# A hybrid decoder block: the next tile's input stage is woven into the output projection

## The diff under test

The input stage and the final stage become generators. After a tile's gates, the weights of the next tile's first units and the x of its first two subtiles are requested, and then the two stages alternate: one subtile of the output projection, one subtile of the next tile's input stage. The residual x gets a place of its own in `t1sz`, and the squares' discarded output goes to `y2` in place of `xs`. Apart from that, q and k are copied out of PSUM by VectorE and no longer by ScalarE.

```diff
-    def phase_X(tok0):
+    def gen_X(tok0):
+        def load(sub):
+            r0 = tok0 + sub * 128
+            dma("sp", xt[:, sub % 2, :], x_d[r0:r0 + 128, :], (), [("xt", sub % 2)], ("xt", sub % 2))
+
+        load(0)
+        load(1)
+        yield
         for sub in range(NSUB):
             slot = sub % 2
-            r0 = tok0 + sub * 128
-            dma("sp", xt[:, slot, :], x_d[r0:r0 + 128, :], (), [("xt", slot)], ("xt", slot))
             act(xs[:], xt[:, slot, :], AF.Square, [("xt", slot)], ["xs", ("ss", sub)],
...
             act(xs[:], xt[:, slot, :], AF.Copy, [("xt", slot), ("rstd", sub)], ["xs"],
                 scale=rstd[:, sub:sub + 1])
+            if sub + 2 < NSUB:
+                load(sub + 2)
             b = nb()
...
+            yield
...
-                act(qT[:, e2, :], bank(b_q), AF.Copy, [("ps", b_q)], [("qT", e2)])
+                cp("dve", qT[:, e2, :], bank(b_q), [("ps", b_q)], [("qT", e2)])
...
-                act(kT[:, e2, :], bank(b_k), AF.Copy, [("ps", b_k)], [("kT", e2)], scale=1.0 / 16.0)
+                ts("dve", kT[:, e2, :], bank(b_k), 1.0 / 16.0, None, ALU.mult, None, [("ps", b_k)], [("kT", e2)])
...
-    def phase_F(tile, tok0):
+    def gen_F(tile, tok0):
...
         s_o = [load_hu(HU_WO + q) for q in range(4)]
+        yield
         for sub in range(NSUB):
...
-                act(xs[:, 0:512], bank(bo[hf]), AF.Square, [("ps", bo[hf])], ["xs", ("ss2", osl, hf)],
+                act(y2[:], bank(bo[hf]), AF.Square, [("ps", bo[hf])], ["y2", ("ss2", osl, hf)],
                     accum=ss2[:, osl, hf:hf + 1])
...
-            dma("sp", xt[:, osl, :], x_d[r0:r0 + 128, :], (), [("xt", osl)], ("xt", osl))
+            xr = t1sz[:, 0:2, :].rearrange("p a t -> p (a t)")
+            xrk = [("t1", 0), ("t1", 1)]
+            dma("sp", xr, x_d[r0:r0 + 128, :], (), xrk, "xr")
...
-            tt("pool", obuf[:], obuf[:], xt[:, osl, :], ALU.add, ["obuf", ("xt", osl)], ["obuf"])
+            tt("pool", obuf[:], obuf[:], xr, ALU.add, ["obuf"] + xrk, ["obuf"])
             dma("sp", out_d[r0:r0 + 128, :], obuf[:], ["obuf"], [("out", tile, sub)], ("st", 0))
+            yield
...
+        gF = gen_F(tile, tok0)
+        next(gF)
+        if tile + 1 < NT_ALL:
+            preR = (load_hu(HU_RX), load_hu(HU_RZ))
+            preM = (load_hu(HU_MX), load_hu(HU_MZ), load_hu(HU_MO))
+            gX = gen_X(tile_tok0(tile + 1))
+            next(gX)
+            for _ in gF:
+                next(gX, None)
+            for _ in gX:
+                pass
```

More of the change, by code:

```diff
@@ L730, in phase_F, with tile_tok0 @@
                     [("ps", bo[hf]), ("rs2", osl), "gpost_bc"], ["obuf"])
-            tt("pool", obuf[:], obuf[:], xt[:, osl, :], ALU.add, ["obuf", ("xt", osl)], ["obuf"])
+            tt("pool", obuf[:], obuf[:], xr, ALU.add, ["obuf"] + xrk, ["obuf"])
             dma("sp", out_d[r0:r0 + 128, :], obuf[:], ["obuf"], [("out", tile, sub)], ("st", 0))
+            yield
         for q in range(4):
             release(s_o[q])
-    for tile in range(NSEQ * NTILE):
+    NT_ALL = NSEQ * NTILE
+    def tile_tok0(tile):
         seq, tl = divmod(tile, NTILE)
[L738 to L744, removed]
+        return seq * S + tl * T
+    preR = (load_hu(HU_RX), load_hu(HU_RZ))
+    preM = (load_hu(HU_MX), load_hu(HU_MZ), load_hu(HU_MO))
+    for _ in gen_X(tile_tok0(0)):
+        pass
+    for tile in range(NT_ALL):
+        first = tile % NTILE == 0
+        tok0 = tile_tok0(tile)
         gG = gen_G(first)
@@ L767, in build @@
                 pass
[L768 to L771, removed]
+        gF = gen_F(tile, tok0)
+        next(gF)
+        if tile + 1 < NT_ALL:
+            preR = (load_hu(HU_RX), load_hu(HU_RZ))
+            preM = (load_hu(HU_MX), load_hu(HU_MZ), load_hu(HU_MO))
+            gX = gen_X(tile_tok0(tile + 1))
[3 more added lines that the diff above has]
+            for _ in gX:
+                pass
+        else:
+            for _ in gF:
+                pass
     S_.emit(nc, es, [k for k in [("st", 0)] if k in S_.dma_count])
```

## What the kernel has to compute

```python
xn = rms_norm(x, g_pre)
proj = einsum("bsd,de->bse", xn, w_in)          # r_x r_z m_x m_z m_o m_i m_f gate_r gate_m
u = causal_dwconv(r_x, ...)
h_r = rg_lru(u, ...)                            # linear recurrence over the tokens
y_r = h_r * silu(r_z)
c = silu(causal_dwconv(m_x, ...))
q, k, v = headwise(c, w_q), headwise(c, w_k) / 16, headwise(m_x, w_v)
h_m = mlstm_chunkwise(q, k, v, i_pre, logf)     # chunks of 128 tokens, 4 heads of 256
y_m = (norm(sigmoid(m_o) * h_m) * g + skip * c) * silu(m_z)
y = sigmoid(gate_r) * (y_r @ w_branch_r) + sigmoid(gate_m) * (y_m @ w_branch_m)
return x + rms_norm(y @ w_out, g_post)
```

## The kernel as it stood

| | before |
|---|---|
| time, median of 2 runs | 2866.18 us (2864.95 to 2867.4) |
| the profiled execution's time | 2863.71 us |
| its span on the slowest core | 2862.2 us |
| TensorE matmuls busy | 1856.0 us (65%) |
| ScalarE busy | 1181.5 us (41%) |
| VectorE busy | 1043.2 us (36%) |
| GpSimd busy | 409.6 us (14%) |
| chain that ended last, by engine | PE 52%, ACT 20%, DVE 11%, DMA 7%, issue 4%, POOL 4% |

### Profiler output for the unedited kernel

One profiled execution on the slowest core, in us unless ns is written; L12 is line 12 of the kernel. 1 busy time (PEld: TensorE's weight loads), 2 busy tenths in 40 slices (PEclk: granted clock), 3 DMA queues, 4 the chain that ended last, 5 costly groups with the idle time before them and its releaser, 6 DMA issues.

```text
span 2862.2 us, 28817 instructions; the slowest of 8 cores (2845.4 to 2862.2 us)
## 1 busy us (share of the span) xinstructions
PE 1856.0 (65%) x9488; PEld 929.2 (32%) x9488; DVE 1043.2 (36%) x2296; ACT 1181.5 (41%) x2034; POOL 409.6 (14%) x829
## 2 busy tenths in 40 slices
PE   0666847578376783757937569375683767846676
PEld 0333423234232342323423235142341333422333
DVE  1344323343233432444324343234532344214442
ACT  0445315552255522555125552255423644135531
POOL 5111011110111102111021110111001210111101
PEclk9988877888777886888968789688796887968878
DMA  8997232113311234112241112411133111331113
GB/s 136 153 149 117 96 125 74 37 60 103 139 45 37 67 96 147 38 44 67 89 154 42 39 60 90 153 48 48 45 117 134 52 46 51 104 132 52 52 61 109
DMA packets 72760, 243.79 MB, mean 85 GB/s; under 512 B 7592, under 2 KB 7976, under 8 KB 72616
## 3 DMA queue, kind: packets, MB, share of 16 engines
q1 hardware_dynamic: 60488, 218.85, 22.8%
q0 software_dynamic: 12128, 23.09, 7.1%
HBM read 248.22 MB, written 37.75 MB: 100 GB/s over the span
## 4 chain that ended last, share of the span: by engine, by line
PE 52%; ACT 20%; DVE 11%; DMA 7%; issue 4%; POOL 4%; SPq 1%; POOLq 0%; ACTq 0%; DVEq 0%
PE ps L300 50%; DMA s_xt<-x 5%; ACT s_a2s L313 3%; ACT L313 3%; PE ps L303 2%; POOL s_obuf L316 2%; ACT s_a_t L313 2%; ACT s_xs L313 2%; DVE s_hh L328 2%; ACT s_t1sz L313 1%; DMA out<-s_obuf 1%; ACT s_ti L313 1%; ACT s_tr L313 1%; DVE s_xnT L316 1%; DMA wbf<-wbig 1%
## 5 line engine op out<-in xcount | busy, mean ns | idle before, releaser
L300 PE MATMUL ps<-s_xnT,s_ring 128*128 128x512 bf16 x3072 | 829.6, 425 | 17.8 <-DVE s_xnT L316 11.8
L300 PEld LDWEIGHTS ps<-s_xnT,s_ring 128*128 128x128 bf16 x3072 | 321.6, 107 | 457.9 <-issue 195.7
L313 ACT ACTIVATE s_to_<-ps 128x256 f32<-128x256 f32 (+1 forms) x256 | 125.4, 490 | 435.1 <-PE ps L300 434.5
L303 PE MATMUL ps<-s_ident,s_xs 128*128 128x128 bf16 x256 | 32.4, 306 | 403.2 <-ACT s_xs L313 403.2
L316 DVE TENSOR_TENSOR s_smT<-ps,s_maskT 128x128 bf16<-128x128 f32 x128 | 36.6, 286 | 426.4 <-PE ps L300 426.2
L313 ACT ACT_TABLE_LOAD x104 | 133.4, 1283 | 79.2 <-PE ps L300 76.4
L313 ACT ACTIVATE s_xs<-s_xt 128x1024 bf16<-128x1024 f32 x32 | 33.8, 1056 | 311.0 <-DMA s_xt<-x 282.4
L303 PEld LDWEIGHTS ps<-s_ident,s_xs 128*128 128x128 bf16 x256 | 24.8, 137 | 410.7 <-issue 410.7
L325 DVE SCALAR_TENSOR_TENSOR s_Cst<-s_Cst,s_dlt,ps 128x512 f32<-128x512 f32 (+1 forms) x256 | 123.3, 482 | 90.1 <-PE ps L300 69.0
L300 PE MATMUL ps<-s_ring,s_xnT 128*128 128x256 bf16 x1024 | 143.3, 286 | 16.6 <-ACT s_kT L313 6.8
L303 PE MATMUL ps<-s_ident,s_hn 128*128 128x128 bf16 x256 | 45.7, 278 | 145.0 <-ACT s_hn L313 136.0
(11 more groups left out here) (134 smaller groups left out, 3075.5 us busy)
## 6 DMA issues: line engine op xcount, KB each, us to landing
s_ring<-wbf SPq DMA_DIRECT2D x320, 512.0 KB, 3.9
s_xt<-x SPq DMA_DIRECT2D x64, 512.0 KB, 4.4
wbf<-wbig POOLq DMA_DIRECT2D x40, 512.0 KB, 135.4
out<-s_obuf SPq DMA_DIRECT2D x32, 512.0 KB, 2.9
s_gpost_bc<-gpost SPq DMA_DIRECT2D x1, 512.0 KB, 6.3
s_wq<-wqkv POOLq DMA_DIRECT2D x1, 512.0 KB, 44.5
s_wk<-wqkv POOLq DMA_DIRECT2D x1, 512.0 KB, 59.9
s_wv<-wqkv POOLq DMA_DIRECT2D x1, 512.0 KB, 76.0
```

The source lines that it names most:

```text
L300: S_.add("pe", lambda e: e.matmul(out, lhsT, rhs, start=start, stop=stop), reads, writes)
L303: S_.add("pe", lambda e: e.transpose(out, in_, idn), reads, writes)
L313: S_.add("act", lambda e: e.activation(out, in_, func, **kw), reads, writes, multi=accum is not None)
```

## Expected

The prediction took the seven tile boundaries to be bound by one chain of additions, roots, scaling, transposes and projection matmuls. Saving 6.7 us each, 47 us, plus 4 us for q and k, gave 2815 us, range 2780 to 2855.

## Timing with the edit

Change in run time: -2.3%.

| | before | after |
|---|---|---|
| time, median | 2867.73 us (10 runs) | 2801.06 us (11 runs) |
| ratio of the two | | 0.9771, 95% interval 0.9753 to 0.9788 |
| the profiled execution's time | 2863.71 us | 2797.78 us |
| its spans, slowest core and mean of the eight | 2862.2 us, 2851.5 us | 2796.0 us, 2787.4 us |
| boundary, mean of seven and eight cores | 65.3 us | 58.2 us |

"Boundary" is the time from a tile's first projection matmul to the next tile's first mixer matmul, "mixers" from there to the first branch matmul; both are read off TensorE's timelines. Seven boundaries became 49 us shorter, the mixers of seven tiles 12 us and those of the first tile 1 us. That is 62 of the 64 us by which the mean span fell. Three executions of each kernel ran slower, at 2881 to 2960 us; the medians count them, the ratio does not.

A forecast was written before the change was run, and what follows sets the result against it.

The forecast's parts named there:

- The 30.74 us: At a tile boundary, ahead of the input stage: the x load comes late by 30.74 us for ScalarE; the change removes it.
- The rival: At the boundaries, an experiment's theory B: overlap is the gain; without it boundaries take at least 60 to 66 us; no chance given.
- The two chains tied into one: At the boundaries: root behind addition, then scaling, transposes and the next 32 projection matmuls; one round about 12.8 us before clock.
- The boundary's sum: From first addition near 1437.3 us: three rounds, 43 us, last subtile 4.6 us; mixers 6.7 us earlier, 47 us over seven.
- The clock: TensorE in the boundary's rounds: idling some 8 us a round lowers its granted clock; 1.5 us a round added, making 14.3 us.
- The mixers: In the mixers: q and k moved to VectorE leave matmul and eviction (0.61 us each) alternating on the chain; given 4 us.
- The chances: For the whole kernel: faster by over 2%, 0.40; within 2%, 0.57; slower by over 2%, 0.03.

## Review

### Why the prediction was nearly right, and where its sum was short

**The main cause.** The change took 66.7 us off the time by the medians, 2.3%. What saved most of it is that the next tile's x and weights are requested before the output projection, in place of after the last store: in the kernel before, the first root of the input stage stood 14.3 us behind the last residual addition, and with the early requests it follows the addition at once. (The 30.74 us by which the prediction calls the load late are all of ScalarE's idle time there; only the last 12.9 us of them came after the last addition.) Requested early, but with the two stages run one after the other as before, the kernel took 2760.6 us, 40 us less than the change. So weaving the stages together saved nothing of its own: a boundary took 65.3 us before, 58.2 us woven and 52.6 us in turn, so weaving cost 39 us over seven. The rival, that the projection hides the input stage, would have left that kernel no faster than the change. Whether the early x or the early weights matter more was not separated; the wait in the trace is for x, which was requested behind five weight loads.

**The two chains tied into one: right.** The prediction said that GpSimd's root would stand behind the residual addition, and that scaling, transposes and the next projection would follow in single file. The trace shows a root whose input was ready at 1404.11 us start at 1407.57 us, when the addition was done. With the addition moved behind the root, a round fell from 14 to about 12 us and the kernel took 2726.15 us.

**The boundary's sum: right.** A round was given 14.3 us and took 13.8 to 14.1 us; the first addition was put at 1437.3 us, 12.0 us behind the first projection matmul at 1425.28 us, and ended 12.8 us behind it (1394.77 to 1407.61 us); the last input subtile was given 4.6 us and took 4.8 us. The gain of a boundary was put at 6.7 us and is 7.0 us on average over the cores, 49 us in all against the 47 us forecast.

**The clock: right.** 1.5 us a round were added for it. The 32 projection matmuls, 3.6 us in the kernel before at a granted clock of 1.00, took 5.0 to 5.4 us, in rounds that averaged 0.74; the input stage run by itself stays at 0.50, the lower level of 1.2 GHz. The Trainium skill, "TensorE: Matmul & The Clock Gate", Part 1, says that the array gets half its clock by default and the whole of it only after sustained activity; the trace agrees, with 0.50 through eighteen microseconds of scattered transposes and 1.00 through the unbroken projection.

**The mixers: under-sized.** The prediction gave the move of q and k to VectorE 4 us, since the alternation of matmul and eviction on the chain stays, and put nothing else in the mixers. They gained 13 us over the eight tiles (229.2 to 227.5 us a tile). Only a part of that is the move: the kernel before with the move alone gained 9 us (4 to 14), but the changed kernel with q and k put back on ScalarE took 2804.67 us against 2801.06 us, so that the move is worth about 4 us there. So the 4 us for q and k are not shown to be wrong. What the sum lacked are some 8 us that the mixers gained with the new boundary alone: with q and k on ScalarE they took 228.2 us a tile, by the undisturbed tiles of one trace, where the kernel before took 229.2. What in the mixers gained them stays open. The mixers' 9 us above the forecast and the boundary's 2 us make most of the difference between the forecast gain of 51 us and the measured 66.7 us.

**The chances.** 0.57 went to a change within 2% and 0.40 to faster: the forecast of 2815 us lay near the limit, and the 14 us by which the sum was short carried the time over it, to the side that had been held less likely.

### What to carry to other kernels

Before two stages are woven together, follow every engine's instructions through the new order: here one 2.34 us addition ahead of a 0.55 us root put both chains into one, and weaving was worse than running the stages in turn with the loads requested early. The Trainium skill, "Perfetto Trace Analysis", section "Optimization Strategy", says that interleaving regimes with different busiest engines may improve performance; here it did so only once the addition was moved behind the root, 49.0 us a boundary against 52.6 us in turn and 58.2 us as changed. So separate the parts of such a change, and put whatever the other chain waits for first in each engine's order.

### What the runs showed that was not expected

That the alternation would cost time was not seen in the prediction: its round of 14 us is longer than the two rounds it replaces. In the kernel that runs the stages in turn these are 8.0 to 8.8 us from addition to addition in the projection's tail and 4.57 us from root to root in the input stage, 12.6 to 13.4 us in sum. Each woven round has 32 projection matmuls in its chain, 5.0 to 5.4 us at a clock of 0.74 on average; in turn they run through at 1.00 and are done 20 us before the last addition ends. How much of the cost is the clock was not separated. Besides, the first root has to await the first residual x, which lands behind the next tile's weights and two x loads: 3.5 us from its input being ready to its start.
